# Merge gates computed as Strassen block products, with the branch of the pair in front woven between them

**Profile.** How to read it: one execution, slowest core, us unless ns; L and a number is a source line. 1 busy time by engine, 2 the same in 40 slices (tenths; PEclk the granted TensorE clock), 3 DMA queues, 4 the chain that set the end, 5 groups by cost and what they waited for, 6 DMA issues and landing times.

```text
span 2692.2 us, 34796 instructions; the slowest of 8 cores (2687.8 to 2692.2 us)
## 1 busy us (share of the span) xinstructions
PE 2661.6 (99%) x12845; PEld 1245.5 (46%) x12845; DVE 827.9 (31%) x1450; ACT 623.0 (23%) x1194; POOL 258.0 (10%) x413
## 2 busy tenths in 40 slices
PE   7999999999999999999999999999999999999998
PEld 3444554444444444444444445544444444444443
DVE  6330574133522222222450009604153222111224
ACT  3221443243111111100121125424311010111113
POOL 1001222000000000000000002200000000000000
PEclk9999999999999999999999999999999999999999
DMA  8844877425455554444987445543544444444484
GB/s 196 175 77 79 151 139 136 79 56 102 72 109 110 110 102 79 71 79 82 260 182 165 86 78 103 103 81 70 93 71 71 79 77 73 78 77 74 77 203 157
DMA packets 82164, 286.88 MB, mean 107 GB/s; under 512 B 9168, under 2 KB 9552, under 8 KB 80720
## 3 DMA queue, kind: packets, MB, share of 16 engines
q0 software_dynamic: 55440, 201.74, 44.9%
q1 hardware_dynamic: 26560, 82.91, 10.3%
HBM read 469.44 MB, written 16.91 MB: 181 GB/s over the span
## 4 chain that ended last, share of the span: by engine, by line
PE 97%; DMA 2%; DVE 1%; issue 0%; ACT 0%; SPq 0%; DVEq 0%; POOL 0%; ACTq 0%; POOLq 0%
PE ps L498 92%; PE ps L654 1%; PE ps L636 1%; DMA OT<-xs 1%; PE ps L644 1%; DMA RG<-wall 1%; PE ps L683 1%; PE ps L674 1%; PE ps L706 0%; DVE hT L974 0%; DVE GN L980 0%; DVE ES L1116 0%; DVE HX L980 0%; DVE AR L987 0%; DVE AR L990 0%
## 5 line engine op out<-in xcount | busy, mean ns | idle before, releaser
L498 PE MATMUL ps<-hT,RG 128*128 128x512 bf16 (+1 forms) x7360 | 1645.0, 379 | 6.3 <-ACT hT L761 2.2
L498 PEld LDWEIGHTS ps<-hT,RG 128*128 128x128 bf16 x7360 | 717.2, 98 | 838.7 <-issue 10.4
L498 PE MATMUL ps<-OT,RG 128*128 128x512 bf16 x2048 | 458.3, 379 | 0.0
L1301 POOL DMA_DIRECT2D RG<-wall x376 | 200.3, 536 | 2222.2 <-PE ps L498 2141.8
L1220 DVE TENSOR_TENSOR GN<-ps,GN 128x512 f32<-128x512 f32 x192 | 132.7, 691 | 831.6 <-PE ps L498 828.3
L920 ACT ACTIVATE GN<-ps 128x512 f32<-128x512 f32 x192 | 113.9, 596 | 896.8 <-PE ps L498 896.8
L498 PEld LDWEIGHTS ps<-OT,RG 128*128 128x128 bf16 x2048 | 200.2, 98 | 240.7
L498 PE MATMUL ps<-RG,hT 128*128 128x512 bf16 x1008 | 226.2, 381 | 0.0
L498 PE MATMUL ps<-RG,AR 128*128 128x512 bf16 x800 | 173.2, 379 | 0.7 <-DVE AR L1227 0.7
L498 PEld LDWEIGHTS ps<-RG,hT 128*128 128x128 bf16 x1008 | 99.2, 98 | 120.5 <-issue 3.7
L1089 DVE SCALAR_TENSOR_TENSOR AR<-OT 128x384 bf16<-128x384 f32 (+2 forms) x152 | 79.0, 559 | 244.9 <-ACT OT L860 243.9
(11 more groups left out here) (162 smaller groups left out, 1200.6 us busy)
## 6 DMA issues: line engine op xcount, KB each, us to landing
RG<-wall POOLq DMA_DIRECT2D x376, 512.0 KB, 5.6
GN<-row SPq DMA_DIRECT2D x32, 512.0 KB, 5.9
OT<-xr SPq DMA_DIRECT2D x16, 1024.0 KB, 18.8
y<-OT SPq DMA_DIRECT2D x30, 512.0 KB, 3.8
OT<-xs SPq DMA_DIRECT2D x8, 1024.0 KB, 11.8
HX<-xr SPq DMA_DIRECT2D x16, 512.0 KB, 6.4
OT<-xt SPq DMA_DIRECT2D x16, 512.0 KB, 20.5
hT<-wall POOLq DMA_DIRECT2D x8, 512.0 KB, 13.7
```

Of the source, the lines that this page charges most:

```text
L498: ins = pe.matmul(psb(b, n), lhsT=lhsT, rhs=rhs, start=(i == 0), stop=(i == total - 1))
L1301: pool.dma_start(out=RG[:, n % NSLOT, :], in_=wall[row * 128:(row + 1) * 128, :]).then_inc(landed[n % NSLOT], 16)
```

**Old kernel.**

| | us |
|---|---|
| median of 3 runs | 2695.49 |
| lowest and highest run | 2694.78, 2696.48 |
| the profiled execution's own time | 2693.72 |
| its span, slowest core (core 4) | 2692.2 |
| spans of the 8 cores | 2687.8 to 2692.2 |
| TensorE busy | 2661.6 (99%) |
| VectorE busy | 827.9 (31%) |
| ScalarE busy | 623.0 (23%) |
| GpSimd busy | 258.0 (10%) |

**Reference program.**

```
h = rmsnorm(x, norm_gain)                      # 4 x 4096 tokens, D = 2048
proj = h @ w_in                                # (B,S,N_IN)
(q_a, k_a, v_a, z_a, u_b, v_b, z_b, q_c, z_c, gates) = split(proj)   # gates: 3 x 2048 columns
o_a = windowed_gqa_sink(q_a, k_a, v_a, sink) * silu(z_a)             # width 1536
o_b = chunked_spatial_gating(u_b, v_b, ...) * silu(z_b)              # width 1536
o_c = memory_cross_attention(q_c, mem_h, w_kv_mem) * silu(z_c)       # width 1024
g_a, g_b, g_c = split(sigmoid(gates), 3)
merged = (o_a @ w_br_a) * g_a + (o_b @ w_br_b) * g_b + (o_c @ w_br_c) * g_c
x = x + merged @ w_out
return rmsnorm(x, final_gain)
```

**Modification.** The gates of two neighbouring column chunks of one branch (a pair, `m` = 0 to 23 in each tile) are computed together. Pair 0 is computed plainly. From pair 1 on the product is cut into blocks of two chunks, two halves of the tokens and two halves of the terms, in Strassen's scheme in the variant of Winograd: seven block products of 8 matmuls stand for eight. Sums and differences of `hT` (`S1`, `S2`, `S4`, and one written over `hT` itself) are formed on VectorE once per tile; differences of weight chunks (`T` buffers and one written over a chunk) are formed on VectorE for each pair. Four products are accumulated one after another in one bank, which is copied or added out between them; three gates get a further add and a sigmoid in place. The branch matmuls of the pair in front stand between the seven products. The buffers that are needed throughout (`PER`) are stored to DRAM in the first tile and loaded again in the second, as the sums take their place. The statistics of the second tile's tokens move from the merge stage to the stage in front of it. Weight chunks get slots by a plan.

```diff
+NK = (12, 12, 8)
+CH0 = (0, 12, 24)
+
+WINO_ORDER = {12: "1b2b5bb6b3bbb7bbb4b", 8: "1b25b6b3bb7bb4b"}
+
+
+def branch_parts(m):
+    return [("b", m, a, s, p) for a in range(2) for s in range(2) for p in range(NK[m % 3] // 4)]
...
+        if tt == 0 and i == 13:
+            yield ("spill",)
...
         yield from weave([("ub", g, s, p) for s in range(2) for p in range(4)],
                          [("sp", g - 2, s) for s in range(2)] if g >= 2 else [])
-    for cc in range(16):
-        main = []
-        for br, nk in ((0, 12), (1, 12), (2, 8)):
-            main += [("g", cc, br, s, p) for s in range(2) for p in range(4)]
-            main += [("b", cc, br, s, p) for s in range(2) for p in range(nk // 4)]
-        if cc == 0:
-            yield from weave(main[:12], [("sp", g, s) for g in (10, 11) for s in range(2)])
-            yield from main[12:]
-        else:
-            yield from main
-        if tt == 0:
-            if cc < 8:
-                yield ("nstat", 2 * cc)
-                yield ("nstat", 2 * cc + 1)
-            if cc == 9:
-                yield ("nspread",)
-            if cc == 10:
-                yield ("nmm", 0)
-                yield ("nmm", 1)
+        if tt == 0 and 1 <= g <= 8:
+            yield ("nstat", 2 * g - 2)
+            yield ("nstat", 2 * g - 1)
+    if tt == 0:
+        yield ("nspread",)
+
+    plain = [("g", 0, a, s, p) for a, s in ((0, 1), (1, 1), (0, 0), (1, 0)) for p in range(4)]
+    yield from weave(plain[:8], [("sp", g, s) for g in (10, 11) for s in range(2)])
+    yield from plain[8:]
+    for m in range(1, 24):
+        side = iter(branch_parts(m - 1))
+        for e in WINO_ORDER[len(branch_parts(m - 1))]:
+            yield next(side) if e == "b" else ("w", m, int(e))
+    if tt == 0:
+        yield ("dg",)
+        yield from weave(branch_parts(23), [("nmm", 0), ("nmm", 1)])
+    else:
+        yield from branch_parts(23)
...
+        if name[0] == "g":
+            cc, br = name[1:]
+            slot = 2 * ((3 * (cc // 2) + br + 1 + tt) % 2) + cc % 2
+        elif name[0] == "br":
+            slot = 8 + name[1] % 2
...
+WINO_GATE = {2: (0, 0), 3: (1, 0), 7: (1, 1), 4: (0, 1)}
+GATE_FROM = {1: (0, 0), 6: (1, 0), 7: (1, 1), 4: (0, 1)}
...
+    spill_d = nc.dram_tensor("spill", [128, 7168], BF16, kind="Internal").ap()
+    spillf_d = nc.dram_tensor("spillf", [128, 2304], F32, kind="Internal").ap()
...
+        S1, S2, S4 = [PER[:, i * 4096:(i + 1) * 4096].rearrange("p (k t) -> p k t", t=512) for i in range(3)]
...
+        def t_buf(i, m):
+
+            o = {1: 12288, 2: 13312, 4: 14336 + 1024 * (m % 2)}[i]
+            return RG[:, o:o + 1024]
...
+                 "bproj": [0, 1, 2, 3, 4], "sp": [5, 6, 7], "br": [5, 6, 7], "nmm": [2, 3]}
...
+                    elif kind == "w":
+                        m, i = step[1:]
+                        nm = ("w", tt, m, i)
+                        wa, wb = [weights(tt, "g", 2 * (m // 3) + a, m % 3) for a in range(2)]
+                        if i in (1, 6, 7, 4):
+                            b = use(m % 2, nm)
+                        elif i in (5, 3):
+                            b = use(2 + m % 2, nm)
+                        else:
+                            b = use(4, nm)
+                        if i == 5:
+                            pe.wait_ge(t_set, 4 * (23 * tt + m))
+                        for k in range(8):
+                            lhsT = {1: lambda: stat(wa, k), 2: lambda: stat(wa, 8 + k), 3: lambda: stat(wb, 8 + k),
+                                    7: lambda: stat(wb, k)}.get(i, lambda: t_buf({5: 1, 6: 2, 4: 4}[i], m)[
+                                        :, k * 128:(k + 1) * 128])()
+                            rhs = {1: hT[:, k, 0:512], 2: hT[:, 8 + k, 0:512], 3: S4[:, k, :],
+                                   4: hT[:, 8 + k, 512:1024], 5: S1[:, k, :], 6: S2[:, k, :],
+                                   7: hT[:, k, 512:1024]}[i]
+                            ins = pe.matmul(psb(b, 512), lhsT=lhsT, rhs=rhs, start=(k == 0 and i in (1, 2, 5)),
+                                            stop=(k == 7), skip_group_check=True)
+                        ins.then_inc(full[b], 1)
+                        if i == 5:
+                            LAST[wa] = (now, [FULL[nm]])
+                        elif i == 7:
+                            LAST[wb] = (now, [FULL[nm]])
...
+                    elif kind == "w" and step[2] == 5:
+                        m = step[1]
+                        nm = ("w", tt, m, 5)
+                        if m > 1:
+                            act.wait_ge(*DONE[("w", tt, m - 1, 7)])
+                        act.wait_ge(*FULL[nm])
+                        act.activation(out=CY, in_=psb(BANK[nm], 512), func=AF.Copy).then_inc(evict[BANK[nm]], 1)
+                    elif kind == "w" and step[2] in (2, 3, 7):
+                        m, i = step[1:]
+                        gate = gate_of(tt, m, *WINO_GATE[i])
+                        act.wait_ge(*DONE[("w", tt, m, i)])
+                        act.activation(out=gate, in_=gate, func=AF.Sigmoid).then_inc(gate_set, 1)
+                    elif kind == "w" and step[2] in (1, 6):
+                        m, i = step[1:]
+                        nm, e = ("w", tt, m, i), (tt, m) + GATE_FROM[i]
+                        if GATE_BUF[e] in gate_read:
+                            act.wait_ge(*gate_read[GATE_BUF[e]])
+                        act.wait_ge(*FULL[nm])
+                        act.activation(out=gate_of(*e), in_=psb(BANK[nm], 512), func=AF.Copy).then_inc(evict[BANK[nm]], 1)
+                    elif kind == "w" and step[2] == 4:
+                        m = step[1]
+                        nm = ("w", tt, m, 4)
+                        act.wait_ge(*gate_read[GATE_BUF[(tt, m, 0, 1)]])
+                        act.wait_ge(*FULL[nm])
+                        act.activation(out=gate_of(tt, m, 0, 1), in_=psb(BANK[nm], 512),
+                                       func=AF.Sigmoid).then_inc(evict[BANK[nm]], 1)
...
+            def weight_sum(tt, m, i):
+
+                wa, wb = [chunk(n) for n in gate_chunks(tt, m)]
+                before = 4 * (23 * tt + m - 1)
+                if i == 1:
+                    for n in gate_chunks(tt, m):
+                        dve.wait_ge(*chunk_in(n))
+                    if m == 1:
+                        dve.wait_ge(*FULL[("ub", tt, 11, 1)])
+                    out, x0, x1 = t_buf(1, m), wb[:, 0:1024], wa[:, 0:1024]
+                elif i == 3:
+                    out, x0, x1 = wb[:, 0:1024], wb[:, 1024:2048], wb[:, 0:1024]
+                elif i == 2:
+                    dve.wait_ge(t_set, before + 1)
+                    out, x0, x1 = t_buf(2, m), wb[:, 1024:2048], t_buf(1, m)
+                else:
+                    dve.wait_ge(t_set, before + 3)
+                    out, x0, x1 = t_buf(4, m), wa[:, 1024:2048], t_buf(2, m)
+                dve.tensor_tensor(out=out, in0=x0, in1=x1, op=ALU.subtract).then_inc(t_set, 1)
...
+                        if 2 <= g < 10:
+                            k = g - 2
+                            if s == 0:
+                                if tt == 0 and k == 0:
+                                    dve.wait_ge(spilled, 32)
+                                dve.tensor_tensor(out=S1[:, k, :], in0=hT[:, k, 512:1024], in1=hT[:, 8 + k, 512:1024],
+                                                  op=ALU.add).then_inc(s_own, 1)
+                            else:
+                                dve.wait_ge(s_own, 20 * tt + 2 * k + 1)
+                                dve.tensor_tensor(out=S2[:, k, :], in0=S1[:, k, :], in1=hT[:, k, 0:512],
+                                                  op=ALU.subtract).then_inc(s_own, 1)
...
+                    elif kind == "g" and step[4] == 3:
+                        m, a, s = step[1:4]
+                        if (a, s) == (1, 1):
+                            dve.wait_ge(*FULL[("g", tt, 0, 1, 1)])
+                            for k in range(0, 8, 2):
+                                x_ = hT[:, k:k + 2, 512:1024]
+                                dve.tensor_tensor(out=x_, in0=hT[:, k:k + 2, 0:512], in1=x_,
+                                                  op=ALU.subtract).then_inc(s_own, 1)
+                            weight_sum(tt, 1, 1)
+                            weight_sum(tt, 1, 3)
+                        elif (a, s) == (0, 0):
+                            dve.wait_ge(s_own, 20 * tt + 16)
+                            for k in range(0, 8, 2):
+                                dve.tensor_tensor(out=S4[:, k:k + 2, :], in0=hT[:, 8 + k:10 + k, 0:512],
+                                                  in1=S2[:, k:k + 2, :], op=ALU.subtract)
+                            weight_sum(tt, 1, 2)
+                            weight_sum(tt, 1, 4)
...
+                    elif kind == "w":
+                        m, i = step[1:]
+                        if i in (2, 3, 7):
```

(177 more changed lines are left out.)

126 lines of the change are left out of this document (62 added, 64 removed).

**Forecast.** The prediction took TensorE alone to bound the merge stage: 2695.5 us less 79.3 us for 368 removed matmuls, plus 2 us of costs, gave 2618 us, range 2611 to 2633.

**After the run.** New time over old: 0.9771, so faster.

The time went from 2695.59 to 2634.23 us (median of 4 runs each in the comparison): ratio 0.9771, 95% interval 0.9754 to 0.9788. That is 61.4 us less, where the forecast had 77.5 and no less than 62.5. In some executions of the kernel before and of two experiments the cores of one die ran at a lower granted clock and took 2805 to 3152 us; the times and ratios in this document are of the other executions alone.

A forecast was written before the change was run, and what follows sets the result against it.

The forecast's parts named there:

- the removed matmuls pay in full: Merge stage: 368 fewer gate matmuls at 0.2156 us each shorten the end one for one, 79.3 us, if TensorE stays fed.
- VectorE and ScalarE fit: Merge stage, per pair: 11.0 us added on VectorE and 4.2 us on ScalarE fit beside TensorE's 22.4 or 19.0 us.
- A weight difference: Merge stage, VectorE: four differences of 1024 bf16 columns per pair, at most 0.85 us each.
- The way to a slower end: Evictions and VectorE's queue hold TensorE 1.9 us in each of 46 pairs, 87 us, giving 2705 us; slower by over 0.2%: 0.03.
- the first output chunks, the spill and the reload: Output chunks loading after the last product, plus spill and reload traffic: 0 to 4 us together.
- the reload of the gate chunks: Merge stage: a pair's gate chunks, loaded one pair ahead, need 5.6 us, which fits a pair's 19 us.
- the start of the products: Start of each tile's products: about 10 us of VectorE differences against some 12 us of TensorE work, 0 to 2 us each.

**Why the prediction was right in its direction and wrong in its size.**

The prediction said 2618 us, range 2611 to 2633; it was 2634.23. The main cause of the difference is one load of weights at the end of each tile's merge: TensorE waits 4.8 to 7.9 us for it on every core and then runs at half the clock for a few us, 19.1 us together on the slowest core.

- **TensorE bounds the stage, and the removed matmuls pay in full: right.** The kernel has exactly 368 fewer TensorE instructions (12845 to 12477), and in the middle of the merge a matmul costs 215.6 ns before (2319 in 500 us) and after (1948 in 420 us). The sum would have given 2695.5 - 79.3 = 2616.2 us.
- **VectorE and ScalarE fit: right.** VectorE's busy share in the merge went from 20% to 42% and ScalarE's from 10% to 20%, and TensorE waited 0.5 us for a sum on the core shown. A weight difference took 0.68 us where the prediction had put 0.85 as the most. The way to a slower end, a wait of 1.9 us in every pair, didn't come: inside the merge TensorE was busy for 420 of 420 us.
- **The end of each tile's merge: wrong, and this is the main cause of the missed size.** The prediction gave the first output chunks, the spill and the reload together 0 to 4 us. It priced the reload of the gate chunks, which are loaded one pair ahead, and not that of the branch chunks, which have one slot for each of the two column chunks of a pair. As long as there is a next pair, five of its products and 16 or 24 branch matmuls stand between the last use of the second slot and its next need (56 or 64 matmuls, by the order of the steps, 12 to 14 us); at pair 23 there are no products left, and only 16 branch matmuls (3.5 us) lie between. The output chunks that the prediction named did not hold TensorE themselves: two of them, 512 KB each, were issued ahead of the branch chunk of 256 KB, which landed 8.5 to 10.7 us after its own issue. The slowest core waited 6.35 and 7.62 us, and the clock, at 0.50 after the idle time, made the 16 matmuls behind each wait take 6.2 us instead of 3.6. That is 6.35 + 7.62 + 2.6 + 2.5 = 19.1 us on that core. With only the load order swapped, the branch chunk ahead of the two output chunks, the kernel took 2623.69 us, 10.5 less; with dummy matmuls that keep TensorE busy during the wait it took 2629.37, 4.9 less, which is about the clock's part.
- **The step ahead of the merge: not priced.** The statistics moved into a stage in which ScalarE's evictions feed TensorE; a pass over data that had not landed held ScalarE for 9.73 us on the slowest core, and TensorE for 2.6 to 2.9 us on four cores. With the statistics one group later the kernel took 2631.05 us, 3.2 less.
- **The whole.** With the statistics later and the last branch slot released ahead of the last product the kernel took 2616.68 us: 17.5 of the 18 us that lay between the measured time and the bare sum are back. So the missing time was in the main these two waits and the clock behind them, with the statistics as a small part. That the time comes so near the bare sum is partly luck: waits of up to 2.87 us for the branch chunk were left, and against them stand waits that the sum doesn't count, two of 0.8 us and one of 0.9 us for ScalarE in the second tile, which every core of the kernel before has and none of the changed kernel. What took those away, no run shows. That the start of the products would cost 0 to 2 us a tile is borne out (0.5 to 1.5 us in the first tile, none in the second).

The Trainium skill (DMA: Bandwidth & Descriptors, Anatomy of one DMA) fits a load issued by GpSimd with 2.0 us plus its bytes over 436 GB/s. For 256 KB that is an estimate of 2.6 us; this case's trace has a median of 4.0 us for loads of that size, and 8.5 to 10.7 us for the one behind 1 MB, so the measurement decides. The Trainium skill (TensorE: Matmul & The Clock Gate, What's actually happening) says that the array's clock is 1.2 GHz when it has been idle and 2.4 GHz when busy; the trace agrees, with a granted clock of 0.50 behind the waits and of 1.00 behind the dummy matmuls.

**What to carry to other kernels.**

When work is woven between other work, look at the last round, where there is nothing left to weave with: for each buffer, count the time between its last use and its next need there, and compare it with issue to landing under the traffic of that moment, with what stands ahead in the queue. In a kernel that TensorE bounds, a wait has to be priced with the clock behind it: here 14.0 us of waits cost 19.1. Issue the load that is needed next ahead of larger ones that are needed later: that order alone gave 10.5 us here.

**What the runs showed of the hardware.**

- A granted clock of 0.50 also stood behind short waits: with the load order swapped and the statistics later, 2.02 us of idle time were followed by 16 matmuls in 5.30 us (clock 0.50 from 2497 to 2499 us), while with the order alone 2.75 us were followed by 16 in 3.61 us (clock 1.00). The length of the wait alone did not decide it.
- Where TensorE waited for it, the load of 256 KB was there 4.7 to 7.2 us after its issue with two loads of 512 KB right behind it, 5.1 to 7.5 us when issued 1.7 us ahead of them, and 8.5 to 10.9 us when issued behind them.
